# Eight modulation chunks accumulated as rows of one PSUM bank and turned into columns once

**Profiler page.** The page is one execution under the profiler, slowest core; times in us unless marked ns, Lnnn a source line. Parts: engine busy times, 40 slices in busy tenths (PEclk is TensorE's granted clock), DMA queues, the critical chain, the costliest instruction groups (busy, mean ns, idle before and its releaser), DMA issues.

```text
span 654.4 us, 9874 instructions; the slowest of 8 cores (641.8 to 654.4 us)
## 1 busy us (share of the span) xinstructions
PE 559.5 (85%) x3866; PEld 498.9 (76%) x3866; DVE 474.5 (73%) x857; ACT 343.3 (52%) x523; POOL 157.6 (24%) x72
## 2 busy tenths in 40 slices
PE   2676999868898869997999678939999999999992
PEld 1326999756787749885898456828999999999992
DVE  2499389687754879999898777475577666666656
ACT  3615683544557758677556751224454445555522
POOL 0070182540001000000000000221555555555500
PEclk9966999969999959998888767766899999999998
DMA  8998585971004215663443394120655555556502
GB/s 258 348 328 275 163 245 118 232 217 35 2 1 168 90 62 197 225 226 114 138 135 129 113 311 155 48 82 33 194 180 179 192 188 182 183 186 189 168 2 64
DMA packets 24975, 103.95 MB, mean 159 GB/s; under 512 B 2528, under 2 KB 6624, under 8 KB 21856
## 3 DMA queue, kind: packets, MB, share of 16 engines
q1 hardware_dynamic: 21872, 94.91, 45.7%
q10 hardware_dynamic: 3056, 8.40, 4.5%
HBM read 99.09 MB, written 1.05 MB: 153 GB/s over the span
## 4 chain that ended last, share of the span: by engine, by line
PE 59%; DVE 26%; ACT 7%; DMA 3%; issue 3%; POOL 0%; SPq 0%; DVEq 0%; ACTq 0%
PE psum L1071 19%; PE psum L968 10%; PE psum L1084 9%; PE psum L860 4%; PE psum L1041 3%; PE psum L992 3%; DMA x_own<-in_x_own 3%; PE psum L946 2%; DVE gated_input L1391 2%; PE psum L829 2%; DVE x_own L1135 2%; PE psum L925 2%; DVE xc L1269 1%; DVE swapped L1187 1%; DVE scan_input L1377 1%
## 5 line engine op out<-in xcount | busy, mean ns | idle before, releaser
L536 POOL TENSOR_TENSOR stream_lo<-stream_raw,stream_hi 128x1024 fp32r<-128x1024 f32 x44 | 104.7, 2398 | 307.6 <-PE psum L1041 212.7
L1071 PE MATMUL psum<-h_hi,stream_hi 128*128 128x258 f32 x352 | 102.4, 291 | 8.1 <-DVE h_lo L1552 8.0
L1071 PE MATMUL psum<-h_hi,stream_lo 128*128 128x258 f32 x352 | 101.4, 288 | 0.0
L1071 PE MATMUL psum<-h_lo,stream_hi 128*128 128x258 f32 x352 | 101.3, 288 | 0.0
L1569 DVE TENSOR_TENSOR act<-silu_gate,conv_val 128x256 f32<-128x256 f32 x22 | 44.9, 2041 | 50.0 <-ACT silu_gate L804 49.9
L1071 PEld LDWEIGHTS psum<-h_hi,stream_hi 128*128 128x128 f32 x352 | 68.8, 195 | 9.7 <-issue 8.7
L761 ACT ACTIVATE stream_hi<-stream_raw 128x1024 fp32r<-128x1024 f32 x66 | 67.0, 1050 | 8.9 <-PE psum L1084 8.9
L1071 PEld LDWEIGHTS psum<-h_lo,stream_hi 128*128 128x128 f32 x352 | 69.3, 197 | 0.0
L1071 PEld LDWEIGHTS psum<-h_hi,stream_lo 128*128 128x128 f32 x352 | 69.1, 196 | 0.0
L968 PE MATMUL psum<-x_unit_hi,wxr_hi 128*128 128x256 f32 x224 | 66.3, 296 | 0.0
L968 PE MATMUL psum<-x_unit_hi,wxr_lo 128*128 128x256 f32 x224 | 65.4, 292 | 0.0
(11 more groups left out here) (272 smaller groups left out, 1386.9 us busy)
## 6 DMA issues: line engine op xcount, KB each, us to landing
stream_raw<-in_stream SPq DMA_DIRECT2D x66, 512.0 KB, 3.8
wmod_rest<-in_w_mod SPq DMA_DIRECT2D x8, 2048.0 KB, 8.5
win_raw<-in_w_in SPq DMA_DIRECT2D x14, 512.0 KB, 6.5
x_tokens<-in_x_tokens ACTq DMA_DIRECT2D x14, 512.0 KB, 5.7
x_unit<-in_x_units SPq DMA_DIRECT2D x7, 1024.0 KB, 10.7
wmod<-in_w_mod SPq DMA_DIRECT2D x3, 2048.0 KB, 27.4
gate_w<-in_gates SPq DMA_DIRECT2D x11, 512.0 KB, 4.0
x_own<-in_x_own SPq DMA_DIRECT2D x4, 1046.0 KB, 12.2
```

The costliest lines, as they stand in the source:

```text
L536: nc.gpsimd.tensor_tensor(s_lo[c][:], s_raw[raw_at(n)][:], s_hi[c][:].bitcast(F32), ALU.subtract).then_inc(s_slo["pool"], 1)
L1071: mm = pe.matmul(psum[:, bank, 0:EXT], w_part[c][:, kt, :], x_part[:, kt, :], start=(kt == 0 and w_part is s_hi and x_part is h2_hi), stop ...
```

**Starting point.**

- time, median of 3 executions: 666.43 us (665.08 to 679.61)
- profiled execution's own time: 656.24 us
- its span, slowest core: 654.4 us
- spans of the 8 cores: 641.8 to 654.4 us
- mean granted TensorE clock of the slowest core: 0.892
- TensorE busy: 559.5 us (85%)
- VectorE busy: 474.5 us (73%)
- ScalarE busy: 343.3 us (52%)
- GpSimd busy: 157.6 us (24%)
- chain that ended last: PE 59%, DVE 26%, ACT 7%, DMA 3%

**Reference program.**

```python
def adaln(cond, w_mod, b_mod):
    m = (jax.nn.silu(cond) @ w_mod + b_mod)[..., None, :]
    return jnp.split(m, 6, axis=-1)
...
    for l in range(DEPTH):
        sh1, sc1, g1, sh2, sc2, g2 = adaln(c, w_mod[l], b_mod[l])
        csh1, csc1, cg1, csh2, csc2, cg2 = adaln(c_ctx, w_mod[l], b_mod[l])
        h = modulate(rms_norm(x, norm1_g[l]), sh1, sc1)
        hc = modulate(rms_norm(ctx, norm1_g[l]), csh1, csc1)
        out_l, out_c = token_mixer(h, hc, ...)
        x = x + g1 * out_l
        x = x + g2 * conv_ffn(modulate(rms_norm(x, norm2_g[l]), sh2, sc2), w_up[l], ffn_conv_w[l],
                              ffn_conv_b[l], w_down[l])
    return rms_norm(x, final_g)
```

**Modification.** The stationary operand of a chunk becomes a strip of 32 columns that is zero but for one column, and the place of this column differs from chunk to chunk. So chunk j adds into row j of each strip of bank 7, and the eight chunks accumulate there. ScalarE copies the bank once, TensorE turns it into columns once, and VectorE takes all 32 columns in one instruction. Chunk 0 is multiplied in step 0 ahead of the gate products, and step j then multiplies chunk j + 1. Lines of the loads are not touched.

```diff
+        n_rest = MOD2_CHUNKS
+        silu_rest = sb("silu_c_for_rest", [P, (KD - 1) * STRIP + STRIP + n_rest - 1])
+        pick = sb("pick_row_of_strips", [P, n_rest])
...
+                act.wait_ge(s_zero, 2)
+                act.wait_ge(s_silu, 1)
+                act.activation(silu_rest[:, n_rest - 1::STRIP], silu_c[:, 0:2 * KD:2], ACT.Copy).then_inc(s_silu, 1)
...
-                def take_row(j):
-                    act.wait_ge(s_mod2, j + 1)
-
-                    act.wait_ge(s_col2, j)
+                def take_rows():
+                    act.wait_ge(s_mod2, MOD2_CHUNKS)
                     act.activation(mod_row[:], psum[:, 7, :], ACT.Copy).then_inc(s_row2, 1)
...
                     sigmoid_table()
-                    take_row(j)
...
                 rate_tanh(LAST_PASS)
+                take_rows()
                 decays([LAST_PASS])
-                take_row(UNITS)
...
                 def modulate(j):
 
-                    if j >= 1:
-                        pe.wait_ge(s_modx, j)
                     pe.wait_ge(s_wm2, 16 * (j + 1))
-                    mod_chunk(7, w_mod2).then_inc(s_mod2, 1)
-
-                def turn(j):
-                    pe.wait_ge(s_row2, j + 1)
-                    turn_chunk(0).then_inc(s_col2, 1)
+                    if j == 0:
+                        pe.wait_ge(s_silu, 2)
+                    for kt in range(KD):
+                        at, first = STRIP * (kt % STRIPS), STRIP * kt + MOD2_CHUNKS - 1 - j
+                        mm = pe.matmul(psum[at:at + STRIP, 7, :], silu_rest[:, first:first + STRIP], w_mod2[:, kt, :],
+                                       start=(j == 0 and kt < STRIPS), stop=(j == MOD2_CHUNKS - 1 and kt >= KD - STRIPS), tile_position=(0, at))
+                    mm.then_inc(s_mod2, 1)
+
+                def turn_rows():
+                    pe.wait_ge(s_row2, 1)
+                    for m in range(PER_CHUNK):
+                        at = m * MOD2_CHUNKS
+                        mm = pe.matmul(psum[:, 7, at:at + MOD2_CHUNKS], mod_row[:, m * P:(m + 1) * P], pick[:], start=True, stop=True)
+                    mm.then_inc(s_col2, 1)
...
                     if j >= 1:
                         pe.wait_ge(s_xev, 2 * j)
-                    if j >= 1:
-                        turn(j - 1)
                     if j == 0:
...
+                        modulate(0)
                     for p in STEP_PASSES[j]:
                         gate_products(p)
...
                         if p == STEP_PASSES[j][-1]:
-                            modulate(j)
+                            modulate(j + 1)
                 gate_products(LAST_PASS)
...
                 pe.wait_ge(s_xev, 2 * UNITS)
-                turn(UNITS - 1)
-                modulate(UNITS)
-                turn(UNITS)
+                turn_rows()
...
-                def take_modulation(j):
-                    m0, n = j * PER_CHUNK, PER_CHUNK
-                    dve.wait_ge(s_col2, j + 1)
-                    dve.tensor_tensor(mod2[:, m0:m0 + n].unsqueeze(2), psum[:, 7, 0:2 * n].rearrange("p (m z) -> p m z", z=2)[:, :, 0:1],
-                                      col("b_mod", 2 * KD + m0, n).unsqueeze(2), ALU.add).then_inc(s_modx, 1)
+                def take_modulation():
+                    dve.wait_ge(s_col2, 1)
+                    dve.tensor_tensor(mod2[:].rearrange("p (j m) -> p j m", m=PER_CHUNK),
+                                      psum[:, 7, 0:4 * KD].rearrange("p (m j) -> p j m", m=PER_CHUNK),
+                                      col("b_mod", 2 * KD, 4 * KD).rearrange("p (j m) -> p j m", m=PER_CHUNK), ALU.add).then_inc(s_modx, 1)
...
                     take_unit(j)
-                    if j >= 1:
-                        take_modulation(j - 1)
...
                 gate_input(LAST_PASS)
-                take_modulation(UNITS - 1)
+                take_modulation()
...
                 add_mix_squares(1)
-                take_modulation(UNITS)
```

More of the change, by code:

```diff
@@ L197, in build @@
         silu_c = sb("silu_c", [P, 2 * KD + STRIP - 2])
-        pick = sb("pick_condition", [P, 2])
+        n_rest = MOD2_CHUNKS
+        silu_rest = sb("silu_c_for_rest", [P, (KD - 1) * STRIP + STRIP + n_rest - 1])
+        pick = sb("pick_row_of_strips", [P, n_rest])
         mod1 = sb("mod_sh1_sc1", [P, 2 * KD, 2])
@@ L498, in _ @@
                 nc.gpsimd.memset(silu_c[:], 0.0).then_inc(s_zero, 1)
+                nc.gpsimd.memset(silu_rest[:], 0.0).then_inc(s_zero, 1)
                 g.did(nc.gpsimd.memset(ident[:], 0.0))
@@ L835, in turn_chunk @@
                     for m in range(PER_CHUNK):
-                        mm = pe.matmul(psum[:, 7, at + 2 * m:at + 2 * m + 2], mod_row[:, m * P:(m + 1) * P], pick[:], start=True, stop=True)
+                        mm = pe.matmul(psum[:, 7, at + 2 * m:at + 2 * m + 2], mod_row[:, m * P:(m + 1) * P], pick[:, 0:2], start=True, stop=True)
                     return mm
@@ L1048, in _ @@
                     out_tile(n)
-                pe.wait_ge(s_modx, UNITS + 1)
+                pe.wait_ge(s_modx, 1)
                 square_sums(psum[:, 7, 0:EXT], 2, s_msum)
@@ L1115, in _ @@
                 dve.wait_ge(s_const, 1)
-                dve.tensor_reduce(pick[:], ident[:].rearrange("p (s z) -> p z s", z=STRIP)[:, 0:2, :], AX_X, ALU.add).then_inc(s_pick, 1)
+                dve.tensor_reduce(pick[:], ident[:].rearrange("p (s z) -> p z s", z=STRIP)[:, 0:n_rest, :], AX_X, ALU.add).then_inc(s_pick, 1)
                 v.did(dve.memset(xr_ctx[:], 0.0))
@@ L1506, in _ @@
                 dve.wait_ge(s_xe, 16)
+                dve.wait_ge(s_modx, 1)
                 v.did(dve.scalar_tensor_tensor(aff2[:], mod2[:, 2 * KD:3 * KD], 1.0, col("g2n", 0, KD), ALU.add, ALU.mult))
```

**Predicted.** TensorE was taken to mostly bound the kernel between 243 and 366 us. Stalls +43, turns -5, idle time -4, clock -6 and row copy +0.6 gave +28 us: 694 us, range 682 to 703.

**Effect.** New time over old: 1.065, so slower.

| | before | after |
|---|---|---|
| time, median of 4 executions each | 665.75 us (655.72 to 679.61) | 704.54 us (698.00 to 705.35) |
| profiled execution's own time | 656.24 us | 704.95 us |
| span of the slowest core | 654.4 us | 703.2 us |
| spans of the 8 cores | 641.8 to 654.4 us | 683.3 to 703.2 us |
| TensorE busy | 559.5 us (85%) | 563.0 us (80%) |

The change made the kernel slower by 6.5%: the ratio is 1.065, with a 95% interval of 1.048 to 1.082. The engines' work hardly changed, but the span grew by almost 49 us. So most of the time is in waits. The ratio and all later comparisons leave out executions that took over 1.5% more than the fastest of the same kernel, or in which one half of the chip's cores ran longer at a lower granted clock; here these are two of the four before and none of the four after.

What follows compares the result with a forecast made beforehand.

Steps and rivals of the forecast that it cites:

- The main cause: TensorE's loop, steps 0 to 4: it stands still 8 to 9 us per step for the chunk's load, about +43 us.
- the clock: Last three projections and what goes with them: rested TensorE keeps the full clock, 1.3 us for each projection, -6 us.
- The turns: TensorE's loop: six turns of a chunk are removed, 0.79 us each or a little more, about -5 us.
- The idle time near 303 us: TensorE's wait for VectorE's reading of the previous chunk goes; the stall swallows this idle time, -4 us.
- The row copy: ScalarE: one row copy now stands ahead of the last decays, about +0.6 us.

**Why the prediction was wrong in size.**

The prediction said 694 us with a range of 682 to 703; measured were 704.54 us. The direction and the cause were as forecast, and the time lay 1.5 us above the range.

**The main cause, as forecast.** The change multiplies each modulation chunk one place earlier, but the chunk's load still waits in SyncE's queue behind the gate weights of the same step, which wait for the step's gate products. So five times TensorE stands still until 2 MB have landed. On the slowest core these stands were 44.5 us, where 43 had been forecast. In a later round on one chip, the kernel before took 649 us and the kernel after 698.5 us; with the load sent ahead of the gate weights, and nothing else changed, it took 645.4 us; with the chunks at their old places, and nothing else changed, 647.4 us. This is shown.

**The step that failed: the clock.** The prediction took 6 us off, "if the rested TensorE keeps the full clock in the last three projections and what goes with them", and put the clock of the chunk right behind a stand at nothing. The chain of waits on the slowest core, kernel before, one of these projections and the gate products behind it:

```profile
305.86 13.12 PE psum L968 x96
...
319.92 4.33 PE psum L992 x16
```

and kernel after:

```profile
357.13 11.96 PE psum L972 x96
369.09 3.52 PE psum L1003 x16
```

The gain came on this core: the three projections took 11.96, 11.81 and 11.70 us in place of 13.12, 13.03 and 13.03 us (3.7 us in all), their gate products 0.8 us less each (2.4 us), and two chunks without a stand about 0.8 us less together. But the three projections before them took 12.20, 12.76 and 12.19 us in place of about 11.7 us each, which gives 2 us back, and the five chunks behind the stands took 7.3 us more than before. That is 7 us gained and 9 us lost, so the clock cost this core about 2 us, where 6 us of gain had been forecast. On a core that had the full clock there before (11.71 us for each projection on core 3) nothing was to be gained, and the five chunks cost 8.6 us more. This is what had been left out: each of the five chunks behind a stand ran at a granted clock of 0.50 or 0.51, the lower level of 1.2 GHz, and its 16 matmuls took about 3.64 us in place of the 1.92 us they take at a granted clock of 1.00, 2.4 GHz. That the idle time is the reason was shown by filling part of it with unused matmuls: on one core the chunks that then had 0.87 to 1.78 us of idle time before them took 1.92 us, and those with 3.27 and 7.76 us took 3.61 and 3.64 us. The Trainium skill says the same in "TensorE: Matmul & The Clock Gate", Part 1, where the throttled clock is the engine's resting state and activity releases it, and under "HAM oscillation" it tells of a kernel that waits for a DMA ahead of each tile and begins each tile at the low clock; the trace agrees, with 3.64 us against 1.92 us.

**The turns.** The loop no longer turns each chunk's row into columns. Forecast were 5 us for six turns; on core 3 it was six times 0.79 us, 4.7 us. The whole gain of the row form, once the loads are in time, is smaller if there is one: 645.4 us against 649 us. With the turns gone the loop is paced by VectorE in part: in the kernel with the load sent first, three projections wait 0.4 to 1.2 us for VectorE's low parts of the unit.

**The idle time near 303 us.** Before, TensorE waited there for VectorE's reading of the previous chunk, and the change removes that. Forecast were 4 us; on core 3 it was 3.65 us, on the slowest core 3.67 us.

**The row copy.** Forecast were 0.6 us for ScalarE's copy of the rows ahead of the last decays; the copy took 0.58 us there on core 3.

**The slowest core.** The prediction worked with the median landing and one core. The stands were 40.2 to 41.1 us on one core of each pair of neighbours and 44.5 to 46.4 us on the other, and the time is that of the slowest. Beside that, the profiled execution had two cores at a granted clock of 0.77 to 0.79 between 50 and 222 us, which put 14 us on the slowest one; without these two cores the slowest would have ended at 694.9 and not at 703.2 us. Four executions of the same kernel in the later round took 696.96 to 701.98 us, and its profiled one had no such cores. But another execution of the result took 704.13 us with no core's mean clock below 0.89, so how much of the medians' difference such cores make is open.

Put together: with +2 in place of -6 for the clock, as on the slowest core, the forecast's own sum gives about 702 us, and with core 3's +8.6 about 709 us; measured were 704.54 us. That the measured time lies so near the forecast range is in part luck. In the later round the change cost 49.5 us, from 649.0 to 698.5 us, where +28 us had been forecast. The kernel before had less clock to gain back there: its cores had a mean granted clock of 0.917 to 0.933, where six of the eight had 0.887 to 0.897 in the first profile. That this makes up the difference between the rounds is likely but not shown, as the kernel before was not profiled in the later one.

**What to carry to other kernels.**

When a change moves a consumer earlier, look up in the queue that feeds it what its load waits behind. A load that stands behind another one inherits that one's wait, and a buffer that was read a whole step late hides this completely.

A stand of TensorE costs more than its own length: count the first work behind it at the low clock as well. Here it was 1.7 us for each 8 us of waiting on core 3.

If one kernel shows a mixture of gain and loss, put each half of the cause back alone. Here either the chunk's place or the load's place, put back, gave all 50 us, so the row form could be kept.

**What the runs showed of the hardware.**

In both profiled executions of the kernel after, in two rounds, the stands fell into two classes, with one of each two neighbouring cores in either. View of the waits, TensorE between 236 and 400 us, kernel after, cores 0 to 7 in order (us in total, times, longest us):

```profile
PE psum L983 <- DMA wmod_rest<-in_w_mod: 41.1, 5, 9.2
PE psum L983 <- DMA wmod_rest<-in_w_mod: 46.3, 5, 11.5
PE psum L983 <- DMA wmod_rest<-in_w_mod: 45.5, 5, 11.5
PE psum L983 <- DMA wmod_rest<-in_w_mod: 40.6, 5, 8.7
PE psum L983 <- DMA wmod_rest<-in_w_mod: 44.5, 5, 11.2
PE psum L983 <- DMA wmod_rest<-in_w_mod: 40.5, 5, 8.3
PE psum L983 <- DMA wmod_rest<-in_w_mod: 46.4, 5, 11.7
PE psum L983 <- DMA wmod_rest<-in_w_mod: 40.2, 5, 8.4
```

Taken as pairs are cores 0 and 1, 2 and 3, and so on. The longest stand was 8.3 to 9.2 us on one of them and 11.2 to 11.7 us on the other. The cores of the first kind, apart from core 5 with its low clock, ended at 683 to 686 us, and those of the second kind, apart from core 4, at 692 to 695 us. In the later round it was the same, with 39.8 to 41.8 us and 45.5 to 48.8 us. That the two hinder each other at the memory is argued, not shown. The Trainium skill says in "HBM Reference", Specifications (TRN2), that the two cores of a domain share its bandwidth; no run here separates this from other reasons.

The granted clock can also be low on one pair of cores alone: 0.77 to 0.79 on cores 4 and 5 of the profiled execution of the kernel after between 50 and 222 us, with 0.92 and 0.96 on core 3 at the same time. It came and went between executions of one kernel: the mean clock of these two cores was 0.855 to 0.868 in two of the result's four executions and 0.89 or more in the other two.
